# State products in split parts: one change to a hybrid state-space decoder layer

## The diff under test

State products are computed from fp32r high and low parts of B and of weighted x, three matmuls for each chunk. ScalarE writes the high part of transposed B, VectorE the low part out of the same PSUM bank; for weighted x, ScalarE writes the high part in a new job "xw" and GpSimd the low part, once its split of weights has come four units further. The B tile's last chunk, the core's own, is no longer transposed. Job "state" moves from the end of the iteration in which T of the third tile lies to the next one, behind P. In the tail the state stands behind WB 0, y behind WB 1, and WB 2 moves ahead of the transposes of y. The ring of raw window weights has two places, not three. The sum of gate bias is written to tg itself, and h_f takes the place of v_sc.

```diff
-WIN_RING = 3
+WIN_RING = 2
...
-            ("conv", 2), ("Z", 0), ("T", 1), ("SCX", 0)]
+            ("conv", 2), ("Z", 0), ("T", 1), ("xw", 1), ("SCX", 0)]
     for i in range(3, 3 * GROUPS - 1):
         g, r = divmod(i, 3)
-        jobs += [("P", i)] + (between.get(i, []) if r else [("A", g - 1)]) + [("Q", i), ("T", i - 1), ("tap", i)]
-        jobs += own[i][0] + [("conv", i)] + own[i][1]
-        jobs += [("mod", m) for m in gate_mods.get(i, ())] + [(("state", "y", "yT")[r], g - 1)]
-        jobs += [("rms", g - 1)] if r == 2 else []
+        jobs += [("P", i)] + (between.get(i, []) if r else [("A", g - 1)]) + ([("state", g - 1)] if r == 1 else [])
+        jobs += [("Q", i), ("T", i - 1), ("tap", i)] + own[i][0] + [("conv", i)] + ([] if r == 1 else [("xw", i - 1)])
+        jobs += own[i][1] + [("mod", m) for m in gate_mods.get(i, ())] + ([("y", g - 1)] if r == 1 else [])
+        jobs += [("yT", g - 1), ("rms", g - 1)] if r == 2 else []
...
-             ("T", i - 1), ("WA", 2 * g - 2), ("GT", 0), ("T", i), ("WA", 2 * g - 1), ("A", g),
-             ("state", g), ("WB", 0), ("y", g), ("WB", 1), ("yT", g), ("rms", g), ("WB", 2), ("WA", 2 * g), ("mix", 0),
+             ("T", i - 1), ("xw", i - 1), ("WA", 2 * g - 2), ("GT", 0), ("T", i), ("xw", i), ("WA", 2 * g - 1), ("A", g),
+             ("WB", 0), ("state", g), ("WB", 1), ("y", g), ("WB", 2), ("yT", g), ("rms", g), ("WA", 2 * g), ("mix", 0),
...
+    def weighted_steps(i):
+
+        return 2 * tile_kind(i)[0] + tile_kind(i)[1]
...
-                        a_.copy(bt[:, 4 * k:4 * k + 4, :], tb[(t + k) % 2][:].rearrange("p (c n) -> p c n", c=4)
-                                ).then_inc(t_free[(t + k) % 2], 1)
+                        a_.copy(bt_hi[:, 4 * k:4 * k + n_c, :],
+                                tb[(t + k) % 2][:, 0:P * n_c].rearrange("p (c n) -> p c n", c=n_c)).then_inc(bt_hi_s, 1)
+                elif kind == "xw":
+
+                    cols = slice(P * (tile_kind(i)[1] - 1), P * tile_kind(i)[1])
+                    wait_weighted(act, i)
+                    a_.copy(xw_hi[:, :, cols], xw[:, 0:CH - 1, cols]).then_inc(xw_hi_s, 1)
...
+            weighted_at = {unit[job] + RING - 1: job[1] for job in jobs if job[0] == "xw"}
...
             for n in range(2, n_units):
                 if not lo_by_vector(n) and n not in whole_units:
                     split_lo(n)
+                if n in weighted_at:
+
+                    i = weighted_at[n]
+                    cols = slice(P * (tile_kind(i)[1] - 1), P * tile_kind(i)[1])
+                    pool.wait_ge(xw_hi_s, weighted_steps(i))
+                    for c in range(0, CH - 1, 2):
+                        cs = slice(c, min(c + 2, CH - 1))
+                        last = g_.tensor_tensor(xw_lo[:, cs, cols], xw[:, cs, cols], xw_hi[:, cs, cols], ALU.subtract)
+                    last.then_inc(xw_lo_s, 1)
...
-                        for c in range(4):
+                        for c in range(3 if h and tile_kind(i)[1] == 0 else 4):
...
                     for r in range(3):
-                        for k in range(2):
-                            wait_t_read(pe, tfill[("T", 3 * i + r)] + k)
+                        wait_weighted(pe, 3 * i + r)
+                    pe.wait_ge(xw_lo_s, weighted_steps(3 * i + 2))
                     pe.wait_ge(bo_s, i + 1)
                     pe.wait_ge(c_ready, i + 1)
                     for c in range(CH - 1):
-                        mm(bank[:, 0:GW], bt[:, c, :], xw[:, c, :], start=c == 0, stop=c == CH - 2)
+                        three(bank[:, 0:GW], bt_hi[:, c, :], bt_lo[:, c, :], xw_hi[:, c, :], xw_lo[:, c, :], c == 0,
+                              c == CH - 2)
```

More of the change, by code:

```diff
@@ L191, in build @@
     bt_at = top[0]
-    bt = place("bt", [P, CH, P])
+    bt_hi = place("bt_hi", [P, CH - 1, P], F32R)
+    bt_lo = place("bt_lo", [P, CH - 1, P], F32R)
     xw_at = top[0]
     xw = place("xw", [P, CH, GW])
+    xw_lo = place("xw_lo", [P, CH - 1, GW], F32R, at=xw_at)
+    xw_hi = place("xw_hi", [P, CH - 1, GW], F32R)
     xt_at = top[0]
@@ L203, in build @@
     v_sc = place("v_sc", [P, KT, P], at=xt_at + 28672)
-    h_f = place("h_f", [P, KT, P])
+    h_f = place("h_f", [P, KT, P], at=xt_at + 28672)
     c_row = place("c_row", [1, D], at=bt_at)
@@ L230, in build @@
     scc = place("scc", [P, 2, WIN])
-    tz = place("tz", [P, HALF])
     ident = place("ident", [P, P])
@@ L298, in build @@
     dt_sum_s, dts, dta, exp_a_s = S("dt_parts_added"), S("dt_steps"), S("dt_act_steps"), S("exp_a_ready")
-    bo_s = S("b_own_copied")
+    bo_s, bt_hi_s = S("b_own_copied"), S("b_hi_written")
+    xw_hi_s, xw_lo_s = S("weighted_x_hi"), S("weighted_x_lo")
     c_s, c_ready, v_s = S("c_taps"), S("c_ready"), S("v_steps")
@@ L374, in wait_u_lo, with wait_weighted @@
         eng.wait_ge(ulo_vec, kt + 1 if kt < KT - 1 else KT + 1)
+    def wait_weighted(eng, i):
+        for k in range(2):
+            wait_t_read(eng, tfill[("T", i)] + k)
+    def weighted_steps(i):
+        return 2 * tile_kind(i)[0] + tile_kind(i)[1]
     def bg_of(k):
@@ L576, in _ @@
                     for k in range(2):
+                        n_c = (4, 3)[k]
                         wait_t(act, t + k)
-                        a_.copy(bt[:, 4 * k:4 * k + 4, :], tb[(t + k) % 2][:].rearrange("p (c n) -> p c n", c=4)
-                                ).then_inc(t_free[(t + k) % 2], 1)
+                        a_.copy(bt_hi[:, 4 * k:4 * k + n_c, :],
[4 more added lines that the diff above has]
+                    a_.copy(xw_hi[:, :, cols], xw[:, 0:CH - 1, cols]).then_inc(xw_hi_s, 1)
                 elif kind == "C":
@@ L593, in _ @@
                     wait_o_read(act, o)
-                    a_.activation(tg[:, HALF * i:HALF * (i + 1)], tz[:], ACT.Tanh, scale=0.5).then_inc(tg_s, 1)
+                    a_.activation(tg[:, HALF * i:HALF * (i + 1)], tg[:, HALF * i:HALF * (i + 1)], ACT.Tanh, scale=0.5
+                                  ).then_inc(tg_s, 1)
                 elif kind == "A":
@@ L867, in _ @@
                     v.tensor_scalar(wdec[:, CH - 1, :], dt_m[:, CH - 1, :], 1.0, None, ALU.mult).then_inc(dts, 1)
-                elif kind == "T" and tile_kind(i)[1]:
+                elif kind == "T" and tile_kind(i)[1] == 0:
+                    g = tile_kind(i)[0]
+                    for k in range(2):
+                        n_c = (4, 3)[k]
+                        dve.wait_ge(bt_hi_s, 2 * g + k + 1)
+                        v.tensor_tensor(bt_lo[:, 4 * k:4 * k + n_c, :],
+                                        tb[(t + k) % 2][:, 0:P * n_c].rearrange("p (c n) -> p c n", c=n_c),
+                                        bt_hi[:, 4 * k:4 * k + n_c, :], ALU.subtract).then_inc(t_free[(t + k) % 2], 1)
+                elif kind == "T":
                     g, j = tile_kind(i)[0], tile_kind(i)[1] - 1
@@ L924, in _ @@
                     dve.wait_ge(bg_in, 16 * (k + 1))
-                    if k:
-                        dve.wait_ge(tg_s, k)
-                    v.tensor_tensor(tz[:], ow[o % 2][:], bg_of(k)[:], ALU.add).then_inc(o_free[o % 2], 1)
+                    v.tensor_tensor(tg[:, HALF * i:HALF * (i + 1)], ow[o % 2][:], bg_of(k)[:], ALU.add
+                                    ).then_inc(o_free[o % 2], 1)
                 elif kind == "state":
```

## The program it belongs to

```python
u = layer_norm(x) * (1 + scale) + shift            # 1024 x 1024
proj = u @ w_in                                    # z, x, B, C, dt, four short-convolution parts
xbc = silu(causal_depthwise_conv(xbc, conv_ssm_w, conv_ssm_b))   # x: 2048, B and C: 8 groups x 128
dt = softplus(dt_raw + dt_bias)
...
# scan, per group g of 4 heads (256 columns of x), states of 128 x 256
cb = einsum("blgn,bsgn->blsg", c_, b_)
y_diag = einsum("blsg,blsgr,bsgrp->blgrp", cb, decay, x_)
y_off = einsum("blgn,bgrpn->blgrp", c_, state) * exp(a_cum)
new_state = state * exp(a_end) + einsum("bsgn,bsgr,bsgrp->bgrpn", b_, to_end, x_)
...
y = rms_norm_by_group(y * silu(z)) * ssm_norm_w
y_a = y @ w_branch_a
y_b = (silu(sc_g) * sc_b * conv(sc_c * sc_x)) @ w_branch_b
mixed = (sigmoid(gate_a) * y_a + sigmoid(gate_b) * y_b) @ w_out
out = layer_norm(alpha * x + gate * mixed)
```

## Baseline

| what | before |
| --- | --- |
| time, median of 3 runs | 553.82 us (553.42 to 553.91) |
| profiled execution | 552.09 us, span 550.1 us on the slowest core (543.0 to 550.1) |
| TensorE matmul busy | 517.4 us (94% of the span) |
| GpSimd, VectorE, ScalarE busy | 299.1, 260.3, 230.7 us |
| chain that ended last | TensorE 86%, DMA 6%, VectorE 3% |
| state products on TensorE | 112 records of 128x256 (two for each fp32 matmul) |
| granted TensorE clock, mean of a core | 0.991 to 0.997 |

### One profiled run, no edit

One profiled execution on the slowest core, in us unless ns is written; L12 is line 12 of the kernel. 1 busy time (PEld: TensorE's weight loads), 2 busy tenths in 40 slices (PEclk: granted clock), 3 DMA queues, 4 the chain that ended last, 5 costly groups with the idle time before them and its releaser, 6 DMA issues.

```text
span 550.1 us, 6980 instructions; the slowest of 8 cores (543.0 to 550.1 us)
## 1 busy us (share of the span) xinstructions
PE 517.4 (94%) x2576; PEld 426.1 (77%) x2576; DVE 260.3 (47%) x402; ACT 230.7 (42%) x305; POOL 299.1 (54%) x428
## 2 busy tenths in 40 slices
PE   2299989999999999999999999999999999999994
PEld 0188669888888888888888888888878888887553
DVE  4898475152435065516424642465235417326525
ACT  0677495343256325534371436143624173253200
POOL 1565624656195767684690479046902685494411
PEclk9999997999999999999999999999999999999998
DMA  8998413725157432943661266134241443239692
GB/s 254 335 336 279 139 59 112 254 63 181 38 155 228 154 116 92 282 167 105 215 197 71 64 204 200 53 114 154 76 154 39 153 149 101 97 114 275 211 311 81
DMA packets 26340, 87.78 MB, mean 160 GB/s; under 512 B 2882, under 2 KB 3138, under 8 KB 26308
## 3 DMA queue, kind: packets, MB, share of 16 engines
q1 hardware_dynamic: 26308, 87.35, 49.5%
HBM read 86.81 MB, written 0.52 MB: 159 GB/s over the span
## 4 chain that ended last, share of the span: by engine, by line
PE 86%; DMA 6%; DVE 3%; ACT 1%; POOL 1%; issue 1%; SPq 1%; DVEq 0%; POOLq 0%; ACTq 0%
PE pair L1055 14%; PE pair L1057 14%; PE pair L1056 14%; PE ows L1198 8%; PE ows L1055 5%; PE ows L1056 5%; PE ows L1057 5%; PE tbs L1253 4%; PE tbs L1188 3%; PE pair L1116 3%; DMA raw_tail<-w_units 3%; PE ows L1080 3%; DMA xt<-x 2%; PE pair L1123 1%; PE tbs L1106 1%; PE tbs L1261 1%
## 5 line engine op out<-in xcount | busy, mean ns | idle before, releaser
L645 POOL TENSOR_TENSOR w_lo<-raw,w_hi 128x256 fp32r<-128x256 f32 x336 | 244.7, 764 | 179.7 <-ACT w_hi L491 179.4
L1055 PE MATMUL pair<-u,w_hi 128*128 128x512 f32 x352 | 139.7, 397 | 0.0
L1057 PE MATMUL pair<-u,w_lo 128*128 128x512 f32 x352 | 137.4, 390 | 0.0
L1056 PE MATMUL pair<-u,w_hi 128*128 128x512 f32 x352 | 137.3, 390 | 0.0
L854 DVE SCALAR_TENSOR_TENSOR cv<-pair,par,cv 128x1023 f32<-128x1023 f32 (+2 forms) x72 | 92.1, 1279 | 32.5 <-ACT cv L552 30.8
L491 ACT CAST w_hi<-raw 128x1024 fp32r<-128x1024 f32 x85 | 86.2, 1044 | 48.8 <-DMA raw<-w_units 48.8
L1057 PEld LDWEIGHTS pair<-u,w_lo 128*128 128x128 f32 x352 | 66.1, 188 | 14.0
L1056 PEld LDWEIGHTS pair<-u,w_hi 128*128 128x128 f32 x352 | 66.2, 188 | 13.4 <-issue 0.2
L1055 PEld LDWEIGHTS pair<-u,w_hi 128*128 128x128 f32 x352 | 66.2, 188 | 13.4 <-issue 0.2
L881 DVE TENSOR_TENSOR xw<-tbs,wdec 128x512 f32<-128x512 f32 x32 | 20.6, 686 | 96.8 <-PE tbs L1188 96.8
L558 ACT ACTIVATE cv<-cv 128x1024 f32<-128x1024 f32 x24 | 25.5, 1061 | 79.3 <-DVE cv L854 79.3
(11 more groups left out here) (179 smaller groups left out, 624.9 us busy)
## 6 DMA issues: line engine op xcount, KB each, us to landing
raw<-w_units SPq DMA_DIRECT2D x92, 512.0 KB, 3.9
w_win<-w_windows SPq DMA_DIRECT2D x24, 512.0 KB, 5.9
w_sc<-w_mod SPq DMA_DIRECT2D x16, 512.0 KB, 18.4
raw_tail<-w_units SPq DMA_DIRECT2D x12, 512.0 KB, 7.4
xt<-x SPq DMA_DIRECT2D x8, 512.0 KB, 9.2
wm<-w_mod_gate SPq DMA_DIRECT2D x8, 512.0 KB, 4.5
bg_row<-rows SPq DMA_DIRECT2D x3, 256.0 KB, 5.3
x_own<-x SPq DMA_DIRECT2D x1, 512.0 KB, 7.6
```

What stands on the lines that cost most here:

```text
L645: last = g_.tensor_tensor(lo_unit(n)[:, j, cs], raw_unit(n)[:, j, cs], hi_unit(n)[:, j, cs], ALU.subtract)
L1055: mm(bank, s_hi, m_hi, start=start, stop=False)
L1056: mm(bank, s_hi, m_lo, start=False, stop=False)
L1057: return mm(bank, s_lo, m_hi, start=False, stop=stop)
```

## Forecast, written ahead of the run

The prediction took TensorE to bound the kernel (busy 94% of the span). State waits 10.9, weights in the tail 4.1 and y 1.5, less 6.1 saved, made 10.4 us more, shaded to 9: 563 us, range 556 to 568.

## On the chip

The changed kernel took 615.16 us, median of 6 runs (610.92 to 644.09), against 553.87 us for the kernel before (552.72 to 557.75). Some 60 us were lost, more than six times the 9 us that were forecast.

A forecast was written before the change was run, and what follows sets the result against it.

The forecast's parts named there:

- The direction: Whole kernel: slower, chance 0.85; faster 0.11, within 0.2% 0.04.
- the first mechanism: In the loop: the state waits for GpSimd's low parts, written after ScalarE's high parts, themselves behind the next SiLU; 10.9 us.
- the sum: Whole kernel: 10.9 + 4.1 + 1.5 - 6.1 = 10.4 us more, shaded to 9.
- the state's own wait: In the loop: TensorE stands still before state products in four groups, about 4.6, 4.3, 1.5 and 0.5 us; 10.9 in sum.
- lose nothing: First three groups: a whole projection block stands before the state, so no TensorE time is lost.
- waits of this sort overlap in part: Whole kernel: reason for shading the net loss from 10.4 to 9 us.
- The tail: After the last tile: weights behind tile 22's low part 4.1 us later, and 1.5 us between y's last transposes and product.
- The saving: TensorE: shorter state products save 5.2 us over eight groups, eight dropped transposes 0.9 us; 6.1 us less.
- The ring of two: Raw window weights: the smaller ring should cost nothing, each window still having a tile's product in front of it.

## Looking back

### Why the prediction was wrong in size

The forecast was 563 us (556 to 568), slower by 9 us; 615.16 us were measured, slower by about 60. The direction and the first mechanism were right; most of the loss was not in the sum. A state product multiplies one group's B by its weighted x; the tail is what follows the last tile.

**The main cause.** The low part of weighted x stands in GpSimd's queue, in order, ahead of work that TensorE needs sooner, and waits there for a high part that ScalarE takes late. With all the same work in another order on these two engines (ScalarE's high part right behind the tile's first tap, GpSimd's low part of a group's first x tile two units of weights later) the kernel took 558.92 us, 0.6% (0.3 to 0.9%) over the kernel before: 56 of the 61 us are order. The amount of work was not it: GpSimd was busy 339.1 us there and 335.7 us with the change as made. Without any low part of weighted x the kernel took 562.27 us, no better than with that work in a good order, though there the state still waited 4.2 us for the late high part.

**The step that failed first: only the state's own wait was followed in the loop.** The forecast said of three groups that they "lose nothing", because TensorE had enough work until the state. But in two of those three it stood 4.05 and 2.79 us for an exponential. The forecast looked at the queue behind the new item only in the tail. In the loop the low part of a group's *first* x tile stands, in the trace after, right ahead of the decay matrices and the next weights' low parts. TensorE waited 3.8 us for the decay matrices, in six groups, and 16.8 us for the exponential of their product, which ScalarE reached late because its queue held a copy of weights whose load had been released late by GpSimd. None of that was in the sum. When that low part alone was moved behind two more units of weights, the two waits fell to 1.8 us together and the time to 584.51 us, about half of the loss.

**The state's wait was right in kind and nearly in size.** The forecast had the state wait for its low parts in four groups, 4.6, 4.3, 1.5 and 0.5 us; the trace shows 4.63, 4.45, 1.37 and 4.78 us, 15.2 in all. The last one was missed because GpSimd took another unit of weights ahead of the low part: it wrote weights from 513.05 us and the low part from 515.78, though the high part was there at 512.0. With ScalarE's high part moved ahead of the SiLU and nothing else, the kernel took 579.04 us; the state's waits fell to 4.7 us and those for the exponential to 8.2.

**The clock was not in the sum.** Behind ten of TensorE's waits in the loop and the tail the granted clock fell to half, and the matmuls after them took nearly twice as long (0.21 us for 0.12 in a state product); behind the state's wait of 1.37 us it stayed at 1.00. That cost 22.3 us against 3.4 before, 18.9 us more, nearly a third of the loss. It went with the waits: with ScalarE's high part ahead of the SiLU alone it is 10.5 us, with GpSimd's later low part alone 13.7, and in the better order 4.6, all of it behind a wait at the start. The Trainium skill, in "TensorE: Matmul & The Clock Gate" under "HAM oscillation — how this bites in real kernels", describes the like for a kernel whose matmuls wait for DMA before each tile: the next tile starts at the lower clock, and half of the time spent there is the cost. The trace agrees, with the clock at 0.50 after both waits shown. The step "waits of this sort overlap in part", by which the forecast was shaded down, went the wrong way: ten of the waits brought a slow stretch with them.

**The tail was right in kind and nearly in size.** The forecast had 4.1 us more at the weights of the product WA 13, where TensorE waited 0.9 us before, and 1.5 us between the last transposes of y and their product. The trace after shows a wait of 5.73 us, 4.8 more, and one of 1.47 us, the first again with a stretch at half clock behind it. GpSimd also took two short operations of a norm (0.8 us) between the low part and these weights, which the sum did not have. The waits view puts the 5.73 us down to VectorE's dx, which ended near the same moment; GpSimd's low part of the weights ended at 562.19 us, and the product that needs it started at 562.33. With no low part of weighted x, or with that of tile 22 behind these weights, 0.9 us of this wait is left, as before the change.

**The saving was smaller.** A state product at full clock took 2.51 us after (21 matmuls 0.12 us apart), where 2.4 had been estimated, against 3.02 to 3.13. TensorE's busy time at full clock fell by 1.8 us with the change as made and by 3.6 us in the better order (514.9 busy, 4.6 of it lost to the clock), where 6.1 us had been forecast. One product measured by itself saves 0.51 to 0.62 us, so eight and the dropped transposes would make 5 to 6 us; why the busy time fell by less is not shown. Even without the waits the change would win little, and in the better order 1.5 us in the tail, 3.3 us of state waits and 2 us more at the start (VectorE's low part of B, 3.9 against 2.0 us) are more than that.

**The ring of two was rightly left out.** The kernel before with that alone took 554.56 us, ratio 1.0006 (0.9975 to 1.0036).

Not tried: a ring of three in the changed kernel. In the better order, with the ring of two, TensorE has no wait for a window's weights; what part the ring has in the 0.6% that is left is open.

### What to carry to other kernels

When an engine off the critical path gets a new item, ask what stands behind it in that engine's order, and what the item itself waits for: here a wait of 2.8 us and as much work in GpSimd's queue came back through a slot for raw weights, a DMA and ScalarE's queue as a wait of TensorE, and such a wait stands in six of the eight groups. Follow the queue behind the item, in every stage, not only the consumer of its result. Where TensorE stands still, add a term for the granted clock behind the wait, by what an earlier slow stretch in the same trace shows.

### What was not expected of the hardware

A wait cost more than its length: on the slowest core 45.1 us of added idle time came with 18.9 us of matmul time lost to the clock. The state product shows the two levels side by side: its matmuls of 256 columns follow each other in 0.12 us at a granted clock of 1.00 and in 0.21 us at 0.50. In these timelines of the changed kernel (TensorE; start us, us, line), the first pair is from the group at 126 us, which had no wait, the second from the one behind the wait of 4.63 us.

```profile
126.29 0.28 PE L1091 MATMUL tbs<-xw_hi,bt_hi 128*128 128x256 f32 x1
126.41 0.28 PE L1092 MATMUL tbs<-xw_lo,bt_hi 128*128 128x256 f32 x1
...
319.51 0.41 PE L1091 MATMUL tbs<-xw_hi,bt_hi 128*128 128x256 f32 x1
319.72 0.41 PE L1092 MATMUL tbs<-xw_lo,bt_hi 128*128 128x256 f32 x1
```

The Trainium skill, in "TensorE: Matmul & The Clock Gate" under "Wait — 56ns, not 53.3ns?", gives columns divided by the clock as the pace of back-to-back matmuls, and about 2.5 ns more at the full clock; an estimate by it is 213 ns at 1.2 GHz and 109 ns at 2.4 GHz for 256 columns. The first agrees with the trace, the second is about a tenth short of it for these fp32r products.
